# Two gated linear attentions: decays of blocks formed once, queries and keys carried in place, head pairs alternating by level

**Trace summary.** The page is one execution under the profiler, slowest core; times in us unless marked ns, Lnnn a source line. Parts: engine busy times, 40 slices in busy tenths (PEclk is TensorE's granted clock), DMA queues, the critical chain, the costliest instruction groups (busy, mean ns, idle before and its releaser), DMA issues. The chain is left out here.

```text
span 1380.2 us, 16805 instructions; the slowest of 8 cores (1350.9 to 1380.2 us)
## 1 busy us (share of the span) xinstructions
PE 1150.3 (83%) x6450; PEld 936.8 (68%) x6450; DVE 716.8 (52%) x1362; ACT 464.6 (34%) x949; POOL 255.3 (18%) x251
## 2 busy tenths in 40 slices
PE   0589988887997887989889999978896798657997
PEld 0447778876896766955557788874475668647963
DVE  0761277763247795156994764365789542103310
ACT  0750421533543234133551231213576241103210
POOL 2000044640005452210482221120000000001100
PEclk9899989888999988989999788888997898667879
DMA  9701000012100001054003100470011110985762
GB/s 271 220 2 36 26 0 1 1 60 64 62 1 1 1 1 61 1 169 148 1 1 79 47 17 16 123 199 16 1 61 62 61 61 23 298 170 123 244 220 85
DMA packets 93864, 104.74 MB, mean 76 GB/s; under 512 B 34108, under 2 KB 60284, under 8 KB 93784
## 3 DMA queue, kind: packets, MB, share of 16 engines
q1 hardware_dynamic: 62120, 102.00, 23.6%
q10 hardware_dynamic: 31600, 1.66, 1.6%
q0 software_dynamic: 64, 0.02, 0.0%
HBM read 103.02 MB, written 0.64 MB: 75 GB/s over the span
## 5 line engine op out<-in xcount | busy, mean ns | idle before, releaser
L448 PE MATMUL banks<-chunk_hi,h_hi_at 128*128 128x256 f32 (+1 forms) x384 | 120.4, 314 | 5.4 <-DVE chunk_lo L546 2.5
L2696 PE MATMUL banks<-ffn_inT,weights_at 128*128 128x130 f32 x704 | 97.7, 314 | 29.6 <-DVE ffn_conv L2709 24.4
L449 PE MATMUL banks<-chunk_lo,h_hi_at 128*128 128x256 f32 (+1 forms) x384 | 118.1, 308 | 0.0
L450 PE MATMUL banks<-chunk_hi,h_lo 128*128 128x256 f32 (+1 forms) x384 | 117.8, 307 | 0.0
L2696 PEld LDWEIGHTS banks<-ffn_inT,weights_at 128*128 128x128 f32 x704 | 97.3, 228 | 30.0 <-issue 30.0
L448 PE MATMUL banks<-h_hi_at,chunk_hi 128*128 128x512 f32 x224 | 91.2, 407 | 7.9 <-DVE chunk_lo L546 5.8
L449 PE MATMUL banks<-h_lo,chunk_hi 128*128 128x512 f32 x224 | 89.4, 399 | 0.0
L450 PE MATMUL banks<-h_hi_at,chunk_lo 128*128 128x512 f32 x224 | 89.0, 397 | 0.0
L448 PEld LDWEIGHTS banks<-chunk_hi,h_hi_at 128*128 128x128 f32 x384 | 76.6, 199 | 11.1 <-issue 3.6
L449 PEld LDWEIGHTS banks<-chunk_lo,h_hi_at 128*128 128x128 f32 x384 | 76.5, 199 | 2.4
L450 PEld LDWEIGHTS banks<-chunk_hi,h_lo 128*128 128x128 f32 x384 | 76.1, 198 | 2.6
(11 more groups left out here) (494 smaller groups left out, 2606.6 us busy)
## 6 DMA issues: line engine op xcount, KB each, us to landing
weights_at<-in_w_in SPq DMA_DIRECT2D x13, 2048.0 KB, 11.8
weights_at<-in_w_up SPq DMA_DIRECT2D x22, 1024.0 KB, 10.3
ada_weights<-in_w_ada SPq DMA_DIRECT2D x4, 2048.0 KB, 28.5
weights_at<-in_w_out SPq DMA_DIRECT2D x4, 2048.0 KB, 20.8
weights_at<-in_w_down SPq DMA_DIRECT2D x4, 2048.0 KB, 8.5
x_tiles<-in_x SPq DMA_DIRECT2D x2, 2048.0 KB, 13.7
ada_gate_weights<-in_w_ada SPq DMA_DIRECT2D x2, 2048.0 KB, 16.7
x_ring<-in_x SPq DMA_DIRECT2D x8, 512.0 KB, 3.3
```

What stands on the lines that cost most here:

```text
L448: nc.tensor.matmul(out, a_hi, b_hi, start=start, stop=False)
L449: nc.tensor.matmul(out, a_hi, b_lo, start=False, stop=False)
L450: return nc.tensor.matmul(out, a_lo, b_hi, start=False, stop=stop)
L2696: ins = nc.tensor.matmul(bank(n), w[:, b, c0:c0 + P], k.hnT[:, b, :], start=(b == 0), stop=(b == KB - 1))
```

**Starting point.**

- Time, median of 3 runs: 1375.57 us (1357.27 to 1376.4)
- The profiled execution: span of the slowest core: 1380.2 us (8 cores: 1350.9 to 1380.2)
- PE, DVE, ACT, POOL busy: 1150.3, 716.8, 464.6, 255.3 us
- GLA attention: first level difference to last transpose of outputs: 182.1 to 319.6 us
- HGRN attention: the same: 419.1 to 546.8 us
- First and last copy of GLA outputs out of PSUM begin: 250.9, 314.4 us

**Reference program.**

```python
def chunk_gated_linear_attn(q, k, v, g):
    ...
    def step(state, inp):
        q_c, k_c, v_c, g_c = inp
        b_cum = jnp.cumsum(g_c, axis=2)
        diff = b_cum[:, :, :, None, :] - b_cum[:, :, None, :, :]
        decay = jnp.exp(jnp.where(causal, diff, -jnp.inf))
        scores = jnp.einsum('bhtd,bhsd,bhtsd->bhts', q_c, k_c, decay)
        o_c = (jnp.einsum('bhts,bhsv->bhtv', scores, v_c)
               + jnp.einsum('bhtd,bhdv->bhtv', q_c * jnp.exp(b_cum), state))
        b_last = b_cum[:, :, -1:, :]
        state = (jnp.exp(b_last[:, :, 0, :, None]) * state
                 + jnp.einsum('bhsd,bhsv->bhdv', k_c * jnp.exp(b_last - b_cum), v_c))
        return state, o_c
    ...

# in the first of two transformer blocks (T = 1024, D = 1024, f32)
log_alpha = jax.nn.log_sigmoid(lra @ w_gla_gate2[l] + b_gla_gate[l]) / GLA_GATE_TAU
o_a = chunk_gated_linear_attn(q, k, v, log_alpha)        # 4 heads, key width 64, value width 128
o_a = merge_heads(rms_norm(o_a) * gla_norm_w[l]) * jax.nn.silu(ga)
log_f = jnp.logaddexp(jnp.log(lb), jnp.log1p(-lb) + jax.nn.log_sigmoid(fb))
k_b = (1.0 - lb) * jax.nn.sigmoid(-fb)
o_b = chunk_gated_linear_attn(silu(qb), k_b, ib, log_f)  # 4 heads, key width 64, value width 64
o_b = merge_heads(rms_norm(o_b) * hgrn_norm_w[l]) * jax.nn.silu(gb)
```

**Patch.** The sums of log decays over every block of 1, 2, 4, ..., 128 tokens are formed in the projection stage, by 7 additions of neighbours (HGRN: products of the decays themselves), and GLA's are put through one exponential. In the attention, queries and keys are multiplied in place at each level by the decay of the neighbouring block, so they are carried from one level's boundary to the next. ScalarE copies the right halves of the queries into a zero-padded buffer that TensorE reads. The 14 steps (7 levels x 2 pairs) alternate between the pairs; a step's mask pick is one instruction in place of four, and the last two levels are copied by ScalarE instead. State updates and outputs of both pairs follow all levels. The gap products are spread over the steps, GLA's gates are taken through silu as they are stored, and the norms' gains are applied as a per-partition scale in the last copy. The core of the diff:

```diff
+def decays(m, g, l):
+    return m.decay[:, g, DECAY_AT[l]:DECAY_AT[l] + (T >> l)]
+def decay_levels_dve(nc, dve, m, chain, op, ready):
+    for l in range(LEVELS):
+        dve.wait_ge(chain.sem, ready)
+        src = m.decay[:, :, DECAY_AT[l]:DECAY_AT[l] + (T >> l)].rearrange("p g (n two) -> p g n two", two=2)
+        out = m.decay[:, :, DECAY_AT[l + 1]:DECAY_AT[l + 1] + (T >> (l + 1))]
+        ready = chain.mark(nc.vector.tensor_tensor(out, src[:, :, :, 0], src[:, :, :, 1], op))
+    return ready
...
-        self.bT = p(f"{name}_bT", [P, 2, T], 120)
         self.v = p(f"{name}_v", [P, NT, 4 * dv], 128)
         self.g = p(f"{name}_g", [P, NT, 4 * dv], 144 if dv == P else 136)
-        self.t0 = p(f"{name}_t0", [P, 2, T], 160)
...
-def softplus_act(nc, act, m, chain, ready):
+        self.decay = p(f"{name}_decay", [P, 2, DECAY_W], 160)
...
-            n = d.mark(nc.vector.scalar_tensor_tensor(out=m.t1[:, :, :], in0=m.t0[:, :, :], scalar=0.0, in1=m.t1[:, :, :],
+            n = d.mark(nc.vector.scalar_tensor_tensor(out=m.decay[:, :, 0:T], in0=t0[:, :, :], scalar=0.0, in1=t1[:, :, :],
                                                       op0=ALU.max, op1=ALU.add))
-            dve.wait_ge(d.sem, n)
-            n = d.mark(nc.vector.tensor_scalar(m.t1[:, :, :], m.t1[:, :, :], -1.0 / GLA_TAU, None, ALU.mult))
+            decay_levels_dve(nc, dve, m, d, ALU.add, n)
             run_stores_range(nc, proj, dve, "dve", 12, 14)
-            dve.wait_ge(d.sem, n)
-            summed_decay_dve(nc, dve, m, d)
...
+            for j in range(4, 8):
+                g, half = divmod(j - 4, 2)
+                act.wait_ge(proj.done, j + 1)
+                nc.scalar.activation(m.decay[:, g, half * 512:(half + 1) * 512], proj.bank(j), ACT.Sigmoid).then_inc(forget, 1)
+                nc.scalar.activation(job_out(jobs[j]), proj.bank(j), ACT.Sigmoid, scale=-1.0).then_inc(proj.stored["act"], 1)
...
+                d.mark(nc.vector.tensor_scalar(m.decay[:, g, 0:T], m.decay[:, g, 0:T], om[:, g:g + 1], lb[:, g:g + 1], ALU.mult, ALU.add))
                 d.mark(nc.vector.tensor_scalar(m.kT[:, g, :], m.kT[:, g, :], om[:, g:g + 1], None, ALU.mult))
-            n = d.mark(nc.vector.scalar_tensor_tensor(out=m.t1[:, :, :], in0=m.t2[:, :, :], scalar=0.0, in1=m.t1[:, :, :],
...
+            decay_levels_dve(nc, dve, m, d, ALU.mult, 4)
...
-    plan = {(0, 0): 2, (1, 1): 2}
...
+    plan = {-1: 2, 14: 1, 15: 1}
+    plan.update({s: 1 for s in range(12)})
+    return GapProjection(nc, k, "gla_gates", jobs, [0, 1] * 8, KB, [k.split_ga.settled()], plan)
...
+    plan = {-1: 2, 14: 1, 15: 1}
+    plan.update({s: 1 for s in range(6)})
+    plan.update({s: 1 for s in range(8, 14)})
...
+            pool.memset(QZ[:, :, :, :], 0.0).then_inc(blank, 1)
...
+                pool.tensor_tensor(qk[:, g, :], Q[:, g, :], K[:, g, :], ALU.mult).then_inc(prod, 1)
+            for g in range(2):
+                pool.memset(ST[:, g, :, :, :], 0.0).then_inc(cleared, 1)
...
-            def exponential(s):
-                act.wait_ge(diff, 2 * (s + 1))
-                nc.scalar.activation(E[:, s % 2, :], E[:, s % 2, :], ACT.Exp).then_inc(expd, 1)
+            def pads(s):
+                l, g = divmod(s, 2)
+                act.wait_ge(q_step, s + 1)
+                if s >= 2:
+                    act.wait_ge(score, 2 * (s - 1))
+                for hh in range(2):
+                    rows, h = slice(64 * hh, 64 * hh + 64), 1 << l
+                    nc.scalar.activation(QZ[rows, g, hh, :].rearrange("p (n h) -> p n h", h=h), halves(Q[rows, g, :], h)[:, :, 1, :],
+                                         ACT.Copy).then_inc(padded, 1)
+            def top(s):
+                l, g = divmod(s, 2)
+                h = 1 << l
+                act.wait_ge(placed, g + 1)
+                act.wait_ge(score, 2 * (s + 1))
+                nb = P // (2 * h)
+                for b in range(nb):
+                    rows = slice(2 * h * b, 2 * h * b + h)
+                    src = k.banks[rows, base(s):base(s) + 2, :].rearrange("p c (x n h) -> p (c x) n h", n=nb, h=h)[:, :, b, :]
+                    dst = S[rows, g, :, :, 2 * h * b + h:2 * h * b + 2 * h].rearrange("p i hh t -> p (i hh) t")
+                    ins = nc.scalar.activation(dst, src, ACT.Copy)
+                    if b == nb - 1:
+                        ins.then_inc(copied, 1)
...
+            act.wait_ge(blank, 1)
+            for s in range(SLOTS):
+                pads(s)
+                if s >= 2 * PICKED + 2:
+                    top(s - 2)
+                gap.store_act(act, s - 1)
+                if late_split and s == 7:
+                    act.wait_ge(gap.done, gap.jobs_until(6))
                     late_split(k).split_act(act)
-                act.wait_ge(diag, g + 1)
...
+            for s in (SLOTS - 2, SLOTS - 1):
+                top(s)
+            gap.store_act(act, SLOTS - 1)
+            keys_turned(0)
+            gap.store_act(act, SLOTS)
+            keys_turned(1)
+            gap.store_act(act, SLOTS + 1)
+            nc.scalar.activation(warmed, k.ident[:, 0:1], ACT.Sqrt)
+            store_out(0)
+            take_root(norm_parts[0][0])
+            store_out(1)
+            store_turned(0, 0)
+            store_turned(0, 1)
...
+            gap.run_pe(pe, -1)
+            pe.wait_ge(zeroed, 4)
+            for g in range(2):
+                pe.wait_ge(prod, g + 1)
+                d16 = bank(2 + g)[:, 0:16].rearrange("p (i h) -> p i h", i=NT)
+                for i in range(NT):
+                    ins = nc.tensor.matmul(d16[:, i, :], qk[:, g, i * P:(i + 1) * P], own, start=True, stop=True)
+                ins.then_inc(diag, 1)
+            for s in range(SLOTS):
+                l, g = divmod(s, 2)
+                pe.wait_ge(padded, 2 * (s + 1))
+                if s >= 2:
+                    pe.wait_ge(k_step, s - 1)
+                    if s - 2 < 2 * PICKED:
+                        pe.wait_ge(picked, s - 1)
+                    else:
+                        pe.wait_ge(copied, s - 1 - 2 * PICKED)
+                for i in range(NT):
+                    ins = nc.tensor.matmul(bank(base(s) + i // 4)[:, (i % 4) * P:(i % 4 + 1) * P].rearrange("p (h t) -> p h t", h=2),
+                                           K[:, g, i * P:(i + 1) * P], QZ[:, g, :, i * 64:(i + 1) * 64], start=True, stop=True)
+                    if i % 4 == 3:
+                        ins.then_inc(score, 1)
+                gap.run_pe(pe, s)
+            turn_keys(0)
+            gap.run_pe(pe, SLOTS)
+            states_added(0)
+            turn_keys(1)
+            gap.run_pe(pe, SLOTS + 1)
+            states_added(1)
+            outputs(0)
+            outputs(1)
...
+            def carry(s):
+                l, g = divmod(s, 2)
+                if l == 0:
+                    dve.wait_ge(prod, g + 1)
+                    V.tensor_tensor(Q[:, g, :], Q[:, g, :], decays(m, g, 0), ALU.mult).then_inc(q_step, 1)
+                    return
+                h = 1 << (l - 1)
+                step = decays(m, g, l - 1).rearrange("p (n two) -> p n two", two=2)
+                wide = lambda c: step[:, :, c:c + 1].to_broadcast([P, T // (2 * h), h])
+                right, left = halves(Q[:, g, :], h)[:, :, 1, :], halves(K[:, g, :], h)[:, :, 0, :]
+                dve.wait_ge(padded, 2 * (s - 1))
+                dve.wait_ge(q_step, s - 1)
+                V.tensor_tensor(right, right, wide(0), ALU.mult).then_inc(q_step, 1)
+                dve.wait_ge(score, 2 * (s - 1))
+                if s >= 4:
+                    dve.wait_ge(k_step, s - 3)
+                V.tensor_tensor(left, left, wide(1), ALU.mult).then_inc(k_step, 1)
+            def pick(s):
+                l, g = divmod(s, 2)
+                h = 1 << l
+                nb = P // (2 * h)
+                mask = halves(k.levels[:, l, :], h)[:, :, 1, :].bitcast(U32).unsqueeze(1).to_broadcast([P, 2 * NT, nb, h])
+                dve.wait_ge(score, 2 * (s + 1))
+                dve.wait_ge(placed, g + 1)
+                if s >= 2:
+                    dve.wait_ge(picked, s - 1)
+                src = k.banks[:, base(s):base(s) + 2, :].rearrange("p c (x n h) -> p (c x) n h", n=nb, h=h)
+                dst = S[:, g, :, :, :].rearrange("p i hh (n two h) -> p (i hh) n two h", two=2, h=h)
+                V.copy_predicated(dst[:, :, :, 1, :], mask, src).then_inc(picked, 1)
+            def diagonal(g):
+                dve.wait_ge(diag, g + 1)
+                d16 = bank(2 + g)[:, 0:16]
+                V.tensor_tensor(S[:, g, :, :, :].rearrange("p i hh t -> p (i hh) t"), k.ident[:, :].unsqueeze(1).to_broadcast([P, 2 * NT, P]),
+                                d16.unsqueeze(2).to_broadcast([P, 2 * NT, P]), ALU.mult).then_inc(placed, 1)
...
-                def differences(l):
...
+            for s in range(SLOTS + 2):
+                carry(s)
+                if s in (1, 2):
+                    diagonal(s - 1)
```

(102 more changed lines are left out.)

441 lines of the change are left out of this document (92 added, 349 removed).

**After the run.** Change in run time: -4.3%.

The kernel after takes 1310.4 us (median of 4 runs, 1303.07 to 1317.9), the kernel before 1375.99 us in the same session (median of 4, 1357.27 to 1382.42): ratio 0.957, 95% interval 0.9485 to 0.966. In some executions the cores of one die ran at a lower clock and longer than those of the other; ratios and intervals leave these out.

What follows compares the result with a forecast made beforehand. It took TensorE's waits for VectorE's keys, and the slower clock with them, to bound both attentions. First attention 124 us against 138, second about 12 us gained: 26 us off 1375.57, so 1349 us, range 1322 to 1375.

Steps and rivals of the forecast that it cites:

- What bounds the kernel: Both gated attentions: TensorE waits for VectorE's keys, some 17.5 us in two stretches of the first, with a slower clock.
- The alternation of the pairs: Attention levels: two independent head pairs alternate, so a product's operands are made while the other pair multiplies; no separate size.
- Steps of the first attention: First attention, start to first outputs: about 77 us of products at clock 1.00, plus 8 for start and last-level stalls.
- The tail: End of first attention, both pairs' outputs: 30 us, with 2 ahead, 22.1 on ScalarE, then norm, turning and store.
- The allowance of 9 us for the clock: First attention: 9 us added to the summed 115 for a clock short of 1.00, giving 124 against 138 before.
- The second attention at 12 us: Second attention: gain of about 12 us by the same sum, with a smaller tail and a late weight split's wait.
- Decays formed in the projections: Projection stage: forming the decays there lies under TensorE's continuous work and costs nothing.
- The rival: Both attentions: exposed tail and serial state updates cost 15 us more each, clock 0.83, about 1385 us; no separate chance.

**Why the prediction was wrong.**

**The main cause.** The gain is that TensorE is kept fed in both gated attentions, since VectorE's work at each level now takes less time than TensorE's. In the kernel before VectorE was busy 94.4 us from 182 to 304 us; the products in that stretch take TensorE 89 us at almost full clock (measured with the subtractions left out). On core 0 keys came late four times in the first attention, 13.4 us in all, and TensorE then ran at 1.2 GHz for up to 12 us. After the change VectorE is busy 43 us in the 14 steps and TensorE 72 of their 74 us.

The largest piece of work that went is the two subtractions of log decays at every level. With them left out of the kernel before (its decays are wrong then) and all other instructions kept, the first attention fell from 135.3 to 114.4 us and the second from 127.5 to 109.4 us: 21 and 18 of the 27 and 28 us that the whole change gives. With the subtractions kept in the queue but nobody waiting for them they were 127.7 and 121.9 us. So about two thirds of their cost was VectorE's load and a third their place ahead of the exponential of each level. Those two runs were made on different chips, so the split is good to a few us. The last 6.5 and 9.5 us belong to the rest of the change together; of it the alternation was shown to be worth 4 us in the second attention.

These shares hold for that order of taking the change apart. Turned round, with the padding moved to GpSimd and 22 such subtractions put into VectorE's queue of the kernel after, waited for by nobody, the first attention lost nothing (107.7 us) and the second 6 to 7 us (105.8 us). So leaving out the subtractions is enough for most of the gain and not the only way to it; what counts is whether VectorE's work stays below TensorE's. At 63 us in steps of 74 it did, at 59 us in steps of 62 it did not. How much of VectorE's load was GpSimd's products slowing it (a subtraction took 1.2 us mean, 0.68 us where GpSimd was idle) was not tested by itself.

**What bounds the kernel.** The prediction said that TensorE's waits for VectorE's keys, and the slower clock behind them, held the attentions. That was right: on core 0 the first one lost 13.6 us of idle time and 14.4 us of busy time. It named three things as making the waits, VectorE's subtractions, the exponentials and GpSimd's products. The subtractions were shown to: without them, and with the other two kept, the wait for keys in the first attention fell from 13.4 us (core 0) to 6.3 (every core).

**The alternation of the pairs.** It counted on this to have operands made while the other pair multiplies. With all levels of one pair run before the other's, and all else as in the kernel after, the first attention took 107.3 us, no more than with the alternation, and the second 103.9 against 99.9. What the alternation was credited with comes in the main without it.

**Steps of the first attention.** It put 77 us for the products at full clock and 8 for the start and for stalls, 85 us from the start to the first outputs. Measured: 184.6 to 269.4 us, 84.8. The sum is right, its parts are partly luck: TensorE stood only some 2 us from 185 to 269 us, and the clock of 0.95 in the steps in place of 1.00 cost about 3.6 us (an estimate, 5% of 71.9 busy us).

**The tail.** For the outputs of both pairs at the end it put 30 us: 2 ahead, 22.1 of ScalarE for squares, their reads and copies, and 6 behind. Measured: 23.7 us, from 269.4 to 293.1. The term that is mis-sized is ScalarE's 22.1 us, a sum of the busy times of three groups that overlap. ScalarE's timeline after, start and length of each, shows it.

```profile
271.04 0.28 ACT L992 ACTIVATE gla_square_scratch<-banks 128x128 f32<-128x128 f32 x1 [1.68 <-PE banks L1089]
271.21 0.20 ACT L992 ACTIVATION_READ_ACCUMULATOR gla_square_scratch<-banks 128x1 f32 x1
271.31 0.27 ACT L992 ACTIVATE gla_square_scratch<-banks 128x128 f32<-128x128 f32 x1
271.46 0.20 ACT L992 ACTIVATION_READ_ACCUMULATOR gla_square_scratch<-banks 128x1 f32 x1
271.56 0.28 ACT L992 ACTIVATE gla_square_scratch<-banks 128x128 f32<-128x128 f32 x1
```

A square starts every 0.25 to 0.27 us, though it and its read are listed with 0.28 and 0.20. Both pairs' squares, reads and copies took from 271.0 to 286.3 us, 15.3 us.

**The allowance of 9 us for the clock.** The sum gave 115 us for the first attention and the forecast added 9 for a clock short of full. This is the step that failed most in the first attention: the clock was 0.95 in the steps and 1.00 in the state products, what that cost was already inside the 84.8 us, and the attention took 108.5 us on core 3, less than the sum without the allowance. The waits that held the clock down before are those that the change removes; the allowance counted their clock once more.

**The second attention at 12 us.** Its gain was put by "the same sum" and not worked out from its own rows. It gained 27.6 us, as the first did. Core 0, all of it, before and then after:

```profile
419.20:546.80 127.60, 102.30 (x631) 89.58 (x630) 97.85 (x158) 40.37 (x128) 62.02 (x38) 0.90 0.05 17
```

```profile
391.60:491.90 100.30, 95.33 (x633) 85.18 (x631) 59.67 (x92) 45.42 (x142) 9.93 (x5) 0.96 0.06 22
```

TensorE stood 25.3 us before and 5.0 after; before the scores it waited 18.3 us for keys, then 1.9 us for the padding. So 20 us of standing and 7 us of busy time went. This term, some 16 us, is the largest of the 40 us that the forecast is short; with the allowance of 9 and the tail's 6 it makes 31.

**Decays formed in the projections.** It said that they cost nothing. For the second attention that is right: from the end of GLA's attention to the start of HGRN's it is 99.6 us before and 97.7 after on core 0. The first attention begins 2.4 us later after the change (median of the cores, 182.4 and 184.9 us). On core 0 TensorE is busy 79.9 of the 80 us from 100 to 180 before and all 80 after, so it does not wait for the decays there; where the 2.4 us come from stays open.

**What the sum did not hold.** The kernel's time is the slowest core's. In the profiled execution of before six of eight cores ran the output product of the first block at a flat 0.81 and took some 13 us longer over it than the other two; after, no core did in that stage. The first two rows are cores 0 and 4 of before, the third is core 0 after, all inside that stage. The last is core 3 after, its slowest, in a later stage; core 0 was at 1.00 in the same window.

```profile
780.00:810.00 30.00, 30.00 (x122) 25.67 (x121) 21.60 (x43) 10.19 (x21) 5.04 (x8) 0.81 0.11 37
```

```profile
780.00:810.00 30.00, 30.00 (x144) 25.28 (x143) 22.96 (x50) 8.25 (x19) 6.05 (x7) 1.00 0.11 37
```

```profile
730.00:760.00 30.00, 30.00 (x144) 25.33 (x143) 22.59 (x49) 8.23 (x19) 6.79 (x8) 1.00 0.11 37
```

```profile
940.00:970.00 30.00, 30.00 (x157) 22.73 (x156) 22.18 (x66) 19.42 (x36) 0.00 (x0) 0.81 0.03 5
```

The two cores of before without it took 1350.9 and 1353.9 us; the six after without such a long stretch took 1289.0 to 1299.0. That is a gain of about 58 us. 54.6 us of it are there when the second attention ends (median of the cores, 544.7 and 490.1 us); the last 3 or 4 lie in the stages behind and were not traced. The slowest core was 28 us above its undisturbed neighbours before and 22 us after, so some 6 of the 64 us between these two executions are the slowest core's clock in later stages, and nothing here ties them to the change. Whether the change makes the flat stretch rarer stays open: on the other chips of the experiments kernels of either form had shorter stretches of it, and the output product took 112 to 121 us whatever the attentions did. On two of these chips kernels of the new form, one with small instructions added that cost its attentions nothing and one with the padding on GpSimd (a single execution), were 52 and 57 us faster than the kernel before.

**The rival.** It had the tail and the serial state updates cost 15 us more than allowed in each attention, at a clock of 0.83. The tail cost 6 us less, and the state updates, from 264 to 275 us on core 3, ran beside TensorE's products: TensorE was busy 11.9 of the 12 us from 259 to 271.

**What to carry to other kernels.**

When TensorE waits a few times for one engine, add up that engine's work over a stretch and compare it with what TensorE's products in the same stretch take at full clock; moving a block of it about only moves the waits. Take work off that engine and off the way to the next product first; alternating independent halves matters only in steps where nothing else fills TensorE. In a forecast, once the waits are gone most of the clock's penalty is gone too (0.84 to 0.91 before, 0.95 to 0.98 after in the first attention) and must not be charged again, and busy times of groups on one engine may overlap, so take a chain's length from a timeline.

**What the runs showed of the hardware.**

- After a wait of almost 4 us TensorE ran from 192 to 204 us at 0.50 although it was busy all the time. At half the clock that is about 6 us lost (an estimate). What waits cost in clock differs between cores that run the same program: in the first attention of the kernel before core 0 stood 22.2 us and was busy 115.2 at 0.84, core 3 stood 25.1 us and was busy 107.2 at 0.91.
- Subtractions of 128x512 on VectorE took 0.68 us where GpSimd was idle and up to 2.88 us beside GpSimd's products in the kernel before, 1493 ns mean in one of the two groups; in the first attention every one over 1 us ran beside an instruction of GpSimd, though some that did took 0.68 us too. The Trainium skill, "GPSIMD Engine Reference", section "Specifications", names contention with VectorE's instructions that have two SBUF inputs; the rows agree. Beside GpSimd's plain copies of 64x512 the same subtractions took 997 ns mean.
- The flat 0.81 in the output product lies between the two levels, 0.50 and 1.00. The Trainium skill, "TensorE: Matmul & The Clock Gate", section "Seeing it yourself", tells of a peak-current limit of 13/16 for a whole die once three of its cores run dense products.
